# Landing places for weights in the second pass: three, or up to seven

**Trace summary.** The page is one execution under the profiler, slowest core; times in us unless marked ns, Lnnn a source line. Parts: engine busy times, 40 slices in busy tenths (PEclk is TensorE's granted clock), DMA queues, the critical chain, the costliest instruction groups (busy, mean ns, idle before and its releaser), DMA issues.

```text
span 3126.9 us, 19121 instructions
## 1 busy us (share of the span) xinstructions
PE 1944.9 (62%) x6975; PEld 1233.4 (39%) x6975; DVE 2071.4 (66%) x2009; ACT 752.1 (24%) x887; POOL 931.3 (30%) x522
## 2 busy tenths in 40 slices
PE   7989999979796887888888879778810000000000
PEld 5877888767662344333333344554400000000000
DVE  5867888766678336322222243884399999999998
ACT  4767777745550111000000001221100000000000
POOL 0000000000002124011111110662028568888886
PEclk9999999989998999999999988758955555555555
DMA  6968999974578989899999998879879989999999
GB/s 259 355 259 323 379 371 368 346 271 162 219 265 307 369 342 412 354 379 361 370 376 371 376 350 325 338 298 364 344 268 405 359 334 422 421 409 416 422 421 375
DMA packets 160873, 1083.93 MB, mean 347 GB/s; under 512 B 17403, under 2 KB 25627, under 8 KB 32268
## 3 DMA queue, kind: packets, MB, share of 16 engines
q1 hardware_dynamic: 86844, 545.55, 45.6%
q0 software_dynamic: 73936, 537.17, 43.7%
HBM read 1080.51 MB, written 2.15 MB: 346 GB/s over the span
## 4 chain that ended last, share of the span: by engine, by line
PE 28%; DMA 27%; POOL 18%; DVE 15%; issue 6%; ACT 5%; SPq 0%; DVEq 0%; POOLq 0%; ACTq 0%
DMA ring<-in_weights_dram 26%; POOL row L1944 18%; PE ps L530 16%; PE ps L516 5%; DVE w_lo L1343 4%; DVE resid L1495 3%; ACT w_hi L963 3%; PE ps L521 2%; DVE row L1469 2%; PE ps L495 1%; DVE work L1401 1%; PE ps L798 1%; DVE top_pos L1404 1%; DVE work L1790 1%; DVE work L1408 1%
## 5 line engine op out<-in xcount | busy, mean ns | idle before, releaser
L1469 DVE CUSTOM_DVE_ANT_0 row<-row,xn 128x2048 f32<-128x2048 f32 x256 | 585.1, 2290 | 566.0 <-PE ps L530 528.9
L1944 POOL DMA_INDIRECT row<-in_peer_u_dram,expert x256 | 410.3, 1603 | 1768.6 <-PE ps L530 910.0
L530 PE MATMUL ps<-ring,act 128*128 128x512 f32 (+1 forms) x1504 | 696.8, 615 | 104.3 <-DMA ring<-in_weights_dram 101.4
L1495 DVE SCALAR_TENSOR_TENSOR resid<-row,route,resid 128x2048 f32<-128x2048 f32 x256 | 601.7, 2350 | 112.4 <-PE ps L530 86.6
L1944 POOL DMA_INDIRECT row<-in_peer_v_dram,expert x256 | 517.2, 2020 | 366.2 <-DVE resid L1495 255.9
L1343 DVE TENSOR_TENSOR w_lo<-ring,w_hi 128x2048 fp32r<-128x2048 f32 (+2 forms) x196 | 436.1, 2228 | 124.1 <-ACT w_hi L963 83.3
L530 PEld LDWEIGHTS ps<-ring,act 128*128 128x128 f32 x1504 | 290.9, 200 | 477.8 <-issue 314.8
L963 ACT ACTIVATE w_hi<-ring 128x2048 fp32r<-128x2048 f32 (+2 forms) x196 | 366.0, 1868 | 194.9 <-DMA ring<-in_weights_dram 144.6
L530 PE MATMUL ps<-ring,hid 128*128 128x512 f32 x512 | 233.6, 607 | 37.0 <-DMA ring<-in_weights_dram 37.0
L516 PE MATMUL ps<-w_hi,act_hi 128*128 128x512 f32 (+1 forms) x752 | 214.8, 408 | 16.4 <-ACT w_hi L963 11.3
L521 PE MATMUL ps<-w_lo,act_hi 128*128 128x512 f32 (+1 forms) x752 | 206.7, 397 | 2.3 <-DVE w_lo L1343 2.2
(11 more groups left out here) (192 smaller groups left out, 1577.3 us busy)
## 6 DMA issues: line engine op xcount, KB each, us to landing
ring<-in_weights_dram SPq DMA_DIRECT2D x424, 1024.0 KB, 7.3
resid<-in_weights_dram SPq DMA_DIRECT2D x56, 1024.0 KB, 6.9
ring<-in_weights_dram SPq DMA_DIRECT2D x14, 816.0 KB, 9.1
row<-in_peer_u_dram,expert POOLq DMA_INDIRECT x256, 9.0
kv_mem<-bias_rows SPq DMA_DIRECT2D x4, 1024.0 KB, 13.7
row<-in_peer_v_dram,expert POOLq DMA_INDIRECT x256, 8.9
ring<-in_weights_dram SPq DMA_DIRECT2D x14, 256.0 KB, 3.2
kv_mem<-in_norm_mix_g_dram SPq DMA_DIRECT2D x2, 1024.0 KB, 8.9
```

Of the source, the lines that this page charges most:

```text
L530: mm = e.matmul(ps[bank][:, :m], x[:, k, :], landed(n)[:, at + c:at + c + m], start=begin, stop=ends and k == ks[-1][0], **nochk)
L1469: e.tensor_tensor_reduce(out=rows[s][:, :], in0=rows[s][:, :], in1=xn[:, :], scale=1.0, scalar=0.0, op0=ALU.mult, op1=ALU.add, accum_out=h ...
L1495: e.scalar_tensor_tensor(resid[:, t, :], rows[s][:, :], route[:, t, j:j + 1], resid[:, t, :], ALU.mult, ALU.add).then_inc(*added_row.tick( ...
L1944: e.indirect_dma_start(rows[s][:, :], None, tables[which], bass.IndirectOffsetOnAxis(ap=expert[:, t, j:j + 1], axis=0)).then_inc(row_in[s] ...
```

**Timings so far.**

| what | before |
| --- | --- |
| time, median of three runs | 3118.32 us (3106.49 to 3125.2) |
| profiled execution: time, span | 3128.74 us, 3126.9 us |
| TensorE matmul busy | 1944.9 us (62%) |
| VectorE busy | 2071.4 us (66%) |
| DMA moved, mean rate over the span | 1083.93 MB, 347 GB/s |
| weights queue (q1) | 545.55 MB, 45.6% of 16 engines' span |
| gather queue (q0) | 537.17 MB, 43.7% of 16 engines' span |
| chain that ended last: ring loads, PE L530 | 26%, 16% |
| mean time of a VectorE tile, dot (L1469) and add (L1495) | 2290 ns, 2350 ns |

**Reference program.**

```python
# first block
h = x + stick_breaking_attention(rms_norm(x, g1), w_qkv, q_g, k_g, w_o)    # w_qkv: 2048 x 6144, w_o: 2048 x 2048
h = h + jnp.square(jax.nn.relu(rms_norm(h, g2) @ w_in)) @ w_out            # w_in: 2048 x 8192, w_out: 8192 x 2048
# second block
h = h + hybrid_mixer(rmsnorm(h, g3), w_in_2, ..., w_out_2)                 # compressed, selected and window attention
h = h + peer(rmsnorm(h, g4), wq, subkeys, u, v)
out = rmsnorm(h, final_norm)

def peer(xn, wq, subkeys, u, v):
    q = (xt @ wq).reshape(T, PEER_HEADS, 2, PEER_QDIM // 2)
    s1, s2 = q[:, :, 0] @ subkeys[0].T, q[:, :, 1] @ subkeys[1].T
    ...                                       # top 16 of each, top 16 of the 256 sums: idx, gate (8 heads x 16)
    h = jax.nn.gelu(jnp.einsum('cd,chkd->chk', xc, u[ic]))
    return jnp.einsum('chk,chkd->cd', gc * h, v[ic])
```

**Patch.** Five more places for units of weights, each with the stretch of units in which it may be used: columns 5120 to 7168 of `work` from `qkv` 2 to the end of the feed-forward part, three rows of `kv_mem` in the feed-forward part, and `hid32` from `kvb` to the end. In the second pass there are so three places (first two panels), four (`qkv` 2 to `wo` 1), seven (`in` and `out`), three (`kv`) and four (`kvb` to `wq` 1). The first use of each waits for the last reader of what was there. The clearing of 1536 columns of `late` moves from behind the norm `n2` to behind the norm `n3`. The first pass keeps its four places, and the gathers their buffers, number and pace.

```diff
-        places_in = [ring[:, i, :] for i in range(RING)] + [resid[:, 1, :]]
-        SHARED_UNTIL = first[0, ("wq", 0)]
+
+        places_in = [ring[:, i, :] for i in range(RING)] + [resid[:, 1, :], region(5120, D)]
+        places_in += [kv_mem[:, i, :] for i in (0, 1, 3)] + [hid32[:, :, :].rearrange("p k q -> p (k q)")]
+        X1_LANDING, ROUTE_LANDING, KV_LANDING, HID_LANDING = 3, 4, (5, 6, 7), 8
+        landing_times = {X1_LANDING: (0, first[0, ("wq", 0)]),
+                         ROUTE_LANDING: (first[1, ("qkv", 2)], first[1, ("kv",)]),
+                         HID_LANDING: (first[1, ("kvb",)], len(sizes))}
+        landing_times.update({s: (first[1, ("in", 0)], first[1, ("kv",)]) for s in KV_LANDING})
         slot_of, use_of, previous, last_user, uses = [], [], [], [-1] * len(places_in), [0] * len(places_in)
         for n in range(len(sizes)):
-            s = min(range(RING + (n < SHARED_UNTIL)), key=lambda i: last_user[i])
+            s = min((i for i in range(len(places_in)) if i < RING or landing_times[i][0] <= n < landing_times[i][1]),
+                    key=lambda i: last_user[i])
...
-        landing = [sem(f"weights_in{i}") for i in range(RING + 1)]
+        landing = [sem(f"weights_in{i}") for i in range(len(places_in))]
...
                 norm("n2", t, wide)
-                if t:
-                    q.wait_ge(*stick_o.at((t, NG[t] - 1)))
-                    e.memset(late[:, 0:1536], 0.0).then_inc(*cleared.tick(1))
...
                 norm("n3", t, wide)
+                if t:
+                    e.memset(late[:, 0:1536], 0.0).then_inc(*cleared.tick(1))
...
-                    q.wait_ge(*landing_free(last_user[RING]))
+                    q.wait_ge(*landing_free(last_user[X1_LANDING]))
...
                         if previous[n] >= 0:
                             q.wait_ge(*landing_free(previous[n]))
+                        elif slot_of[n] == ROUTE_LANDING:
+                            q.wait_ge(*route_cut.at((0, 1)))
+                        elif slot_of[n] in KV_LANDING:
+                            q.wait_ge(*stick_o.at((1, NG[1] - 1)))
+                        elif slot_of[n] == HID_LANDING:
+                            q.wait_ge(*used(1, ("out", NH - 1)))
                         src = ins["weights"][places[n]:places[n] + P * sizes[n]].rearrange("(p n) -> p n", p=P)
                         e.dma_start(landed(n), src).then_inc(landing[slot_of[n]], 16)
```

**After the run.** The kernel now needs 3.2% less time.

The changed kernel takes 3015.9 us, median of three runs (3007.58 to 3022.4), against 3118.32 us: a ratio of 0.9675, 95% interval 0.9614 to 0.9735.

The account below looks back on a forecast made before the run. It took transfers to bound the second pass, with DMA engines nearly full at 0.97 busy, so only idle engine time counted: 12 + 7 + 2 + 4 = 25 us off 3118.32 us, giving 3093 us, range 3058 to 3117.

Parts of the forecast that it names:

- The loop: Feed-forward part, three landing places: 9.0 us to land plus 3.4 us of use over three units, 4.1 us each.
- the DMA engines are already 0.97 busy: Feed-forward part: the limit behind the loop, at 367 GB/s; only 3% idle, 16 us, of which 12 are taken.
- upward room: Tail's gathers alone reach 412 GB/s; if the mixture came near 385 through depth alone, another 15 to 25 us would go.
- The query panels: Second pass, DMA share 0.96 for some 110 us and only one place more: 2 us saved.
- The last panels: Share drops to 0.82 around a norm; one more place, about 2.5 us for each of two stalls: 4 us saved.
- Moves the end one for one: What the second pass saves shortens the kernel equally, because the gathers left for the tail are the same.
- The other side: Six weight transfers in flight slow the gathers, delaying VectorE and TensorE's banks, about 0.25 us per tile; ending near 3135 us.

**Why the prediction was wrong: room was hidden behind a busy share of 0.97.**

The main cause of the 102 us: the second pass loads its weights in 1 MB units on one queue, while a second queue gathers table rows in 1 MB tiles. With three landing places at most three 1 MB units of weights were under way or being read, and that kept the DMA engines at about 371 GB/s in the feed-forward part of the second pass; with a fourth they reach 418 GB/s and with seven 421. ("Under way" below is short for under way or being read.) Holding the changed kernel to three units under way, in all its places of memory, gave 3117.82 us, the time of before; holding it to four gave 3022.61 us.

- **The loop was right in kind, its sum a little low.** The prediction had 9.0 us of landing plus 3.4 us of use over three units, 4.1 us a unit. In 360 us of the feed-forward part the kernel before issued 84 units, 4.29 us each. In an unbroken row TensorE does take 3.4 us for each further unit (the chain has 3.71, 7.15 and 10.32 us for one, two and three), but behind some waits its clock was granted at the lower level (0.50) for a few us and a unit's matmuls took 5.4 us. So sums of median landing and use come out too low: 4.1 us against 4.29 with three under way, and (5.0 + 3.6) / 2 = 4.3 against 5.14 with two.
- **The step that failed: "the DMA engines are already 0.97 busy", taken as the limit behind the loop.** The prediction read the DMA busy share (the mean busy share of the 16 DMA engines) as how full they were. From it followed that TensorE's waits for weights could not be had back and that only the 3% of idle engine time counted, 12 us of the feed-forward part and 7 of the norm before it. Measured, that part went from 553.2 to 484.0 us, 69 us: TensorE's waits for weights in it fell by 56 us, from 70.8 to 14.4, and its busy time by 13, from 476.2 to 463.2, at a granted clock of 0.99 in place of 0.98. The share rose from 0.97 to 1.01, but the rate from 371 to 421 GB/s: the mean packet shrank as well, from 294 to 280 ns for weights and from 320 to 280 ns for gathers (busy share times 16 engines times 360 us, over the packets). Why a packet takes longer with less under way was not found out. With two units under way in the feed-forward part the share still read 0.86 at 310 GB/s, 26% below the ceiling, and the kernel took 3189.26 us.
- **The trace of before could have shown it.** In the first pass, from 320 to 600 us, TensorE is busy 278.25 of 280 us, so nobody wants more weights, and still the share reads 0.97 at 370 GB/s (the last three columns are the granted clock, the DMA share and GB/s):

```profile
320.00:600.00 280.00, 278.25 (x1233) 224.63 (x1232) 230.50 (x111) 204.60 (x134) 0.00 (x0) 1.00 0.97 370
```

  A share that reads 0.97 where the demand is the limit can't be the mark of a full engine. And the mixture of weights and gathers had reached the top rate too, in the panels `wo` (behind the first attention) of the second pass, with three places for weights (here the columns are as in the row above, DMA share and GB/s last):

```profile
1200.00:1240.00 40.00, 30.98 (x64) 12.50 (x63) 20.23 (x19) 1.33 (x4) 10.31 (x9) 0.91 1.01 422
```

  There the gathers issued in and behind the attention had piled up: the nine of this window took 21.8 us to land (median), where those of the feed-forward part took 9.9. So it is likely all that is under way, weights and gathers together, that sets the rate; no run changed the gathers. The tail of the same kernel moved 422 GB/s in the same 1 MB pieces with five buffers. The prediction named that as upward room and gave it 15 to 25 us, "if the mixture came near 385 GB/s"; it came to 421. The Trainium skill, "Perfetto Trace Analysis", Identifying the Most-Contended Engine, says to judge DMA by HBM utilization and not by occupancy, since 16 DMA engines make occupancy misleading; these runs agree, with 0.86, 0.96 and 1.01 at 310, 372 and 418 GB/s. The Trainium skill, "DMA: Bandwidth & Descriptors", Bandwidth, has 341 GB/s for a 1 MB transfer and 425 for one of 16 MB, on one core. Here every transfer has 1 MB, and with four to seven units under way they run together at 418 to 421 GB/s, near that figure for 16 MB.
- **The query panels were mis-sized by the same step.** The prediction gave the fourth place 2 us there and nothing in the first attention. A pass has four norms: n1 before the queries, n2 before the feed-forward part, n3 before the second block, n4 before the last panels. From n1 to the last matmul of the queries the second pass took 235.4 us before and 216.2 after, 19.2 less, at 421 to 422 GB/s in place of 362 to 368; held to three under way it took 234.6. The attention behind it kept its 44 us and `wo` its 77 us, so nothing for the attention was right. `wo` had run at 415 to 422 GB/s already before.
- **The last panels.** 4 us were forecast. From n3 to n4 it was 13.3 us less and from n4 to the end 5.6. TensorE's wait for weights from 2110 to 2290 us was 15.4 us before and 2.9 us after, in its counterpart from 2020 to 2170. With the whole second pass held to three under way, the stretch from n4 to the end took 921.7 us (922.0 before, 916.4 after), so there the number is the cause; from n3 to n4 it took 366.0 (372.7 before, 359.4 after), so half of the 13.3 us is shown and the rest may be scatter, as this stretch took 354.6 to 359.9 us in the four traces with a fourth place.
- **"Moves the end one for one" held.** With three under way in the feed-forward part alone the kernel took 3077.39 us, 61 us of the stage's 68 returned, and the rest lies in other stages, within their scatter. With two in place of three there the stage grew by 110.4 us and the span by 113.2. From the last matmul to the end it was 844.5 us before and 848.6 after, so up to 4 us of the saving may be lost in the tail.
- **The other side did not come.** The prediction feared that six weight transfers in flight would slow the gathers. These land in 9.7 us after the change, 9.9 before, beside about six landing units (22 us of landing at 3.71 us a unit). The moved clearing cost nothing that shows: the kernel held to three under way has it too and equals the kernel before.

After the change both limits stand close together in the feed-forward part: 1.5 MB for each unit (with half a gathered tile) at 421 GB/s is 3.74 us, TensorE's own pace 3.6 us (463.2 us busy for 128 units), the unit 3.71 us. That is why the places from the fifth to the seventh bring some 8 us at most.

**What to carry to other kernels.**

Where transfers feed a consumer through N places, compare (landing + use) / N, with the landing as measured with N places, with the unit's time at the best rate the kernel shows anywhere: if the loop is the slower, a place more pays until the best rate is reached, and then stops paying. The loop's sum from medians is a lower bound; here it gave 4.3 us where 5.14 were measured with two units under way, as the consumer slowed down behind its waits. Take that best rate in GB/s from the kernel's own busiest stretch, not the room from the DMA busy share. To see whether buffers help by number or by location, keep them all and hold the issue back by one more wait.

**What the runs showed of the hardware.**

- The DMA busy share is far from linear in the rate: 0.86 at 310, 0.96 at 372, 1.01 at 418 to 422 GB/s. Packets lasted longer with fewer units under way: 321, 294 and 280 ns for weights and 326, 320 and 284 ns for gathers with two, three and four.
- One core reads weights and gathered rows together at 421 GB/s, the same as gathers alone (422), so mixing the two queues cost nothing once four units were under way.
- Three 1 MB units under way or being read, beside gathers that landed in 9.9 us, gave 372 GB/s, four gave 418. With three and a backlog of gathers (21.8 us to land) the rate was 422. Gathers kept their landing time (9.7 to 10.1 us) from three to seven weight units under way, and had 5.6 us at two, while the weights' own landing went from 5.0 to 22 us.
- Behind waits of 2.2 and 3.1 us for a unit of weights TensorE's granted clock read 0.50, the lower of its two levels, for a stretch of the next matmuls, and a unit's eight matmuls took 5.4 us in place of 3.7.
